# Later residual copy, later weight-low work and turned tokens around a state space mixer and its gated linear

### Which function is being tuned?

```python
def s5_mixer(x, ...):                       # bsz 1, seq 1024, D_MODEL 1024, 64 groups of 16, 64 states
    ...
    _, _, s_re, s_im = lax.associative_scan(
        _ssm_combine, (a_seq_re, a_seq_im, bu_re, bu_im), axis=0)
    y = (jnp.einsum('lbgp,ghp->blgh', s_re, c_re.astype(f32))
         - jnp.einsum('lbgp,ghp->blgh', s_im, c_im.astype(f32)))
    y = y.reshape(bsz, seq, D_MODEL) + d_skip.astype(f32) * x.astype(f32)
    h = jax.nn.gelu(y).astype(x.dtype)
    val, gate = jnp.split(h @ w_glu, 2, axis=-1)
    z = val * jax.nn.sigmoid(gate)
    return (z @ w_out).astype(x.dtype)
```

### Which lines change?

The residual copy is issued after the first quarter's Toeplitz copies have landed, and what needs its end (`powers_in(2)`, the clearing of TP[1], and so the Toeplitz copies of q = 1) stays behind it. `inputs_in(3)` goes ahead of `toeplitz(1)` in the queue; `magnitudes(1)` goes ahead of the wait for the copy; ScalarE does `turned_out(1)` ahead of `kernels(1)`. GpSimd waits for the fourth chain's end before its first `weight_low`. `high` and `low` no longer turn tokens; the linear runs on (t c) order, and VectorE's two products that write the gated parts write them in (c t) order. SyncE issues 6 of the last quarter's 8 stores instead of 4, ScalarE 2 instead of 4. Tiles 0 and 1 of the linear are taken together: blocks 0 to 3 of both, 4 and 5 of both, 6 and 7 of both.

```diff
@@ toeplitz(q), SyncE
-                s.wait_ge(s5_zero, 3 if q == 0 else 5)
+                s.wait_ge(s5_zero, 3 if q == 0 else 6)
@@ S5.sp
             inputs_in(2)
+            inputs_in(3)
             toeplitz(1)
-            inputs_in(3)
...
-                for t in range(CK if q < 3 else CK // 2):
+                for t in range(CK if q < 3 else 6):
@@ S5.pool
             wait_done(g, OdOut.done)
-            g.dma_start(spill, HT).then_inc(spilled, 16)
             OdOut.waits(g, "sq_free", 7)
             g.wait_ge(s5p_in, 112)
             magnitudes(0)
+            g.wait_ge(s5_tp, 16 * CK)
+            g.dma_start(spill, HT).then_inc(spilled, 16)
+            g.wait_ge(s5_vt, 8)
+            magnitudes(1)
             g.wait_ge(spilled, 80)
             g.wait_ge(s5_r, 8)
             powers_in(2)
             nc.gpsimd.memset(TP[1], 0.0).then_inc(s5_zero, 1)
-            g.wait_ge(s5_vt, 8)
-            magnitudes(1)
...
             result_in(2)
+            g.wait_ge(s5_st, 4)
@@ chain
-            v.wait_ge(s5_zero, (4, 6, 7, 8)[q])
+            v.wait_ge(s5_zero, (4, 5, 7, 8)[q])
@@ low(k), high(k)
-                tt(PTA[:, 1, k, :].rearrange("p (c t) -> p c t", t=CK), HT[:, k, :].rearrange("p (t c) -> p c t", t=CK),
-                   PTA[:, 0, k, :].bitcast(F32).rearrange("p (c t) -> p c t", t=CK), ALU.subtract).then_inc(s5_part, 1)
+                tt(PTA[:, 1, k, :], HT[:, k, :], PTA[:, 0, k, :].bitcast(F32), ALU.subtract).then_inc(s5_part, 1)
...
-                nc.scalar.activation(PTA[:, 0, k, :].rearrange("p (c t) -> p c t", t=CK),
-                                     HT[:, k, :].rearrange("p (t c) -> p c t", t=CK), ACT.Identity).then_inc(s5_hi, 1)
+                nc.scalar.activation(PTA[:, 0, k, :], HT[:, k, :], ACT.Identity).then_inc(s5_hi, 1)
@@ S5.act
             kernels(0)
-            kernels(1)
             for q in range(3):
                 S5.turned_out(a, q + 1)
+                if q == 0:
+                    kernels(1)
...
-            for t in range(CK // 2, CK):
+            for t in (6, 7):
                 S5.result_out(a, 3, t)
@@ Glu.pe
-            with p.Fori(0, st.tiles // 4) as it:
-                for j in range(4):
+            src = [PTA[:, 0], PTA[:, 1]]
+            for ks in (range(4), range(4, 6), range(6, 8)):
+                for j in range(2):
+                    if ks[0] == 0:
+                        p.wait_ge(evicted[pair(st, j)], (st.n0 + j) // 2 - 1)
+                    split_tile(p, st, j, 2 * Glu.banks(j), src, 0, T, ks=ks, first=(ks[0] == 0), last=(ks[-1] == 7),
+                               block=(lambda k: p.wait_ge(s5_part, k + 1)) if j == 0 else None, ends=(ks[-1] == 7))
+            p.wait_ge(s5_ye, 16)
+            for j in range(2, 4):
+                p.wait_ge(evicted[pair(st, j)], (st.n0 + j) // 2 - 1)
+                split_tile(p, st, j, 2 * Glu.banks(j), src, 0, T)
+            with p.Fori(0, st.tiles // 4 - 1) as it:
+                for j in range(4, 8):
...
-                    split_tile(p, st, j, 2 * Glu.banks(j), [PTA[:, 0], PTA[:, 1]], 0, T, it, 4,
-                               block=(lambda k: p.wait_ge(s5_part, k + 1)) if j == 0 else
-                               (lambda k: p.wait_ge(s5_ye, 16)) if j == 2 else None)
+                    split_tile(p, st, j, 2 * Glu.banks(j), src, 0, T, it, 4)
@@ Glu.dve
-                u, g = (t.rearrange("p (h t) -> p h t", h=2) for t in (bank2(Glu.banks(2 * b)), SG[b % 2]))
-                hi, lo = (ZP[:, ::-1, q, b, :] for q in range(2))
+                u, g = (t.rearrange("p (t h c) -> p t h c", t=CK, h=2) for t in (bank2(Glu.banks(2 * b)), SG[b % 2]))
+                hi, lo = (ZP[:, ::-1, q, b, :].rearrange("p h (c t) -> p t h c", t=CK) for q in range(2))
```

More of the change, by code:

```diff
@@ L262, in split_tile @@
     def split_tile(p, st, j, bank, srcs, at, width, it=None, tiles=0, ks=range(KB), first=True, last=True,
-                   block=None):
+                   block=None, ends=True):
         p.wait_ge(w_lo, span(st.t0 + j - G0 + 1, it, tiles))
@@ L276, in split_tile @@
                                           start=(first and i + q == 0), stop=(last and k == ks[-1] and q == 2))
-        mm.then_inc(w_done[slot(st, j)], 1)
+        if ends:
+            mm.then_inc(w_done[slot(st, j)], 1)
     def matmul_tile(pe, st, j, n, src, it=None, tiles=0, outs=0, width=T, between=None):
```

### What does the profiler show before the change?

How to read it: one execution, slowest core, us unless ns; L and a number is a source line. 1 busy time by engine, 2 the same in 40 slices (tenths; PEclk the granted TensorE clock), 3 DMA queues, 4 the chain that set the end, 5 groups by cost and what they waited for, 6 DMA issues and landing times.

```text
span 4329.7 us, 51371 instructions
## 1 busy us (share of the span) xinstructions
PE 4069.3 (94%) x20059; PEld 3112.7 (72%) x20059; DVE 2002.5 (46%) x2420; ACT 1271.1 (29%) x1883; POOL 1316.0 (30%) x791
## 2 busy tenths in 40 slices
PE   7999998899999998889999999999999899999998
PEld 5776774458777774568888888876666578888886
DVE  4264662865676775561443233323444554323322
ACT  3222330212222221231332232234444633223222
POOL 1430000021111111112344444434444444444443
PEclk8999999999999999999999999999999999999999
DMA  6111004331222215741223323322000032333333
GB/s 232 39 39 54 0 0 143 139 134 65 73 79 72 71 60 170 178 134 49 88 93 97 98 97 97 101 79 73 21 25 20 20 112 92 97 97 97 97 100 104
DMA packets 118827, 372.02 MB, mean 86 GB/s; under 512 B 18004, under 2 KB 33679, under 8 KB 114896
## 3 DMA queue, kind: packets, MB, share of 16 engines
q1 hardware_dynamic: 98416, 296.12, 21.7%
q0 software_dynamic: 12784, 59.50, 3.8%
q10 hardware_dynamic: 7472, 14.22, 0.9%
HBM read 329.37 MB, written 38.06 MB: 85 GB/s over the span
## 4 chain that ended last, share of the span: by engine, by line
PE 33%; issue 15%; POOL 6%; DVE 1%; ACT 1%; POOLq 0%; DMA 0%; ACTq 0%; DVEq 0%
PE banks L274 22%; PE banks L3086 6%; POOL w_parts L259 6%; PE banks L3160 2%; PE banks L3189 1%; PE banks L3176 1%; DVE arena L3294 1%; PE banks L3167 0%; ACT arena L3215 0%; PE banks L3362 0%; DVE arena L3279 0%; DVE banks L2756 0%; ACT resid L2730 0%; DVE arena L2752 0%; ACT arena L3235 0%
## 5 line engine op out<-in xcount | busy, mean ns | idle before, releaser
L259 POOL TENSOR_TENSOR w_parts<-w_ring,w_parts 128x1024 fp32r<-128x1024 f32 x344 | 837.7, 2436 | 1101.9 <-ACT w_parts L252 1101.9
L274 PE MATMUL banks<-x_high,w_parts 128*128 128x512 f32 x2944 | 912.1, 390 | 0.0
L252 ACT ACTIVATE w_parts<-w_ring 128x1024 fp32r<-128x1024 f32 x344 | 364.5, 1060 | 1289.4 <-PE banks L274 1280.8
L274 PEld LDWEIGHTS banks<-x_high,w_parts 128*128 128x128 f32 x2944 | 552.6, 188 | 116.9 <-issue 2.1
L274 PE MATMUL banks<-x_low,w_parts 128*128 128x512 f32 x1472 | 572.8, 389 | 0.0
L274 PE MATMUL banks<-hidden_high,w_parts 128*128 128x512 f32 x1600 | 482.2, 391 | 6.0 <-POOL w_parts L259 6.0
L3294 DVE TENSOR_TENSOR_SCAN arena<-arena,flags 128x128 f32<-128x128 f32 (+3 forms) x192 | 229.6, 1200 | 285.7 <-ACT arena L3235 284.3
L274 PEld LDWEIGHTS banks<-hidden_high,w_parts 128*128 128x128 f32 x1600 | 301.9, 189 | 71.0 <-POOL w_parts L259 6.8
L2978 DVE TENSOR_TENSOR hidden_high<-banks,gate_temps 128x512 f32 (+1 forms) x88 | 60.8, 691 | 571.9 <-PE banks L274 571.8
L274 PEld LDWEIGHTS banks<-x_low,w_parts 128*128 128x128 f32 x1472 | 276.3, 188 | 58.9 <-issue 1.9
L1227 PE MATMUL banks<-parts_b,w_ring_low 128*128 128x512 f32 x896 | 303.6, 405 | 14.7 <-DVE resid_low L391 9.7
(11 more groups left out here) (456 smaller groups left out, 6468.5 us busy)
## 6 DMA issues: line engine op xcount, KB each, us to landing
w_ring<-in_weights SPq DMA_DIRECT2D x488, 512.0 KB, 3.5
arena<-in_hy_dft SPq DMA_DIRECT2D x11, 1536.0 KB, 6.1
s_cl<-arena POOLq DMA_DIRECT2D x4, 1152.0 KB, 5.4
resid<-in_xT ACTq DMA_DIRECT2D x2, 2048.0 KB, 25.9
resid<-in_xT POOLq DMA_DIRECT2D x1, 4096.0 KB, 13.6
arena<-in_fn_seq POOLq DMA_DIRECT2D x1, 4096.0 KB, 18.3
resid_spill<-resid POOLq DMA_DIRECT2D x1, 4096.0 KB, 12.6
s_e<-arena POOLq DMA_DIRECT2D x4, 1024.0 KB, 5.1
```

The source lines that it names most:

```text
L252: nc.scalar.activation(WP[:, g % 2, 0, :], WR[:, (g % RING) * TILE:(g % RING + 1) * TILE], ACT.Identity).then_inc(w_hi, 1)
L259: nc.gpsimd.tensor_tensor(WP[:, g % 2, 1, :], WR[:, (g % RING) * TILE:(g % RING + 1) * TILE], WP[:, g % 2, 0, :].bitcast(F32), ALU.subtrac ...
L274: mm = nc.tensor.matmul(PS[:, bank + h // H, :], w[a][:, k % KB, :], srcs[b][:, k, at + h:at + h + H], start=(first and i + q == 0), stop= ...
```

### How long did it take before?

| what | us |
|---|---|
| median of 3 runs | 4333.94 |
| the profiled execution, its own time | 4331.79 |
| its span | 4329.7 |
| TensorE busy, mean granted clock | 4069.3 (94%), 0.981 |
| residual copy to DRAM, issue to landing | 19.6 |
| the Toeplitz copies of q = 0: time over which the 8 were issued; of q = 1 | 13.25; 7.18 |
| chain(2), from its first operation to that of chain(3) | 1833.68 to 1855.51 |
| chain(2)'s input matmuls end | 1831.94 |
| last two operations of chain(1), each | 1.23 |
| `high` (L2492), `low` (L2436), each of 8 | 1.98, 1.95 (medians) |
| ScalarE copy L252, VectorE subtract L2677: same shape, untransposed | 1.06, 1.23 |
| last half of the results back from DRAM: first issue of its store, load issued, landed | 1886.6, 1893.0, 1897.8 |
| first block's low part after that; last | 1901.8, 1903.6 |
| tile 1 to tile 2 of the linear (rate of a tile) | 10.88 |
| TensorE idle between the linear and the next stage's block 7 | 1.02 |

### What happened to the run time?

About level: a run takes 0.25% less time than it did.

| | before | changed |
|---|---|---|
| median time, us | 4333.92 (20 runs) | 4323.74 (20 runs) |
| ratio of the times | | 0.9975, 95% interval 0.9969 to 0.9982 |
| span of the profiled execution, us | 4329.7 | 4314.7 |

The kernel is 7.8 to 13.4 us faster (interval times 4333.9). One of the changed kernel's 20 runs took 6857.3 us at a mean granted clock of 0.553, and the ratio leaves it out. The two profiled spans differ by 15.0 us, which is too much: the changed kernel's profile reaches the mixer 5 us sooner, in code that the change doesn't touch. That point wanders from 1769 to 1787 us in the profiles of this study.

The account below looks back on a forecast made before the run. VectorE's four chains were taken to set the time first, then the results' way through DRAM into the gated linear, whose TensorE work sets everything after. 5 + 4 + 8 - 1.5 = 15.5 us gained gave 4318 us, range 4310 to 4327.

Parts of the forecast that it names:

- The later residual copy: At the mixer's start: with the copy later, chains start 8 us earlier, but chain(2) waits some 3 us; net 5 us.
- GpSimd's wait for the fourth chain: At the fourth chain's end: weight work moves behind the chain, two operations no longer take 3.25 us; ends 4 us sooner.
- Two tiles together: In the gated linear: tile 1 ends 9 us earlier against the chain's end, about 1 us idle at tile 2; net 8.
- Parts without the turn give back what the longer stores cost: At the results' way through DRAM: last stores take 1.6 us longer on SyncE, and the untransposed parts give it back.
- VectorE's turned writes: At the linear's end: turned writes cost about 0.7 us each, only the last two show; 1.5 us back.

### Why was the prediction right, and where it was wrong?

The prediction was 4318 us (4310 to 4327) and the kernel took 4323.7, faster as forecast and by 10.2 us instead of the 15.5 of its sum. **The main cause of the gain is that the gated linear's first two tiles are taken together.** Added alone to the kernel before, this moved the end of the linear (the second tile of the stage behind it, counted from the mixer's start) 7.0 us forward, with a ratio of 0.9984; taken out of the changed kernel alone, it cost 9.7 us at the end of the linear's tile 1 and 6.9 at the end of the linear, and left a ratio of 1.0003 (0.9994 to 1.0013), no measurable gain. Two parts make the whole gain: with the two tiles together and GpSimd's wait, and nothing else of the change, the end moved 10.9 us forward and the ratio was 0.9972 (0.9962 to 0.9981). The rest of the change brought nothing that shows: the whole change moved the end 8.2 us.

- *The later residual copy: 8 us won at the first chain, 3 lost at the third, net 5.* This step failed. The first chain did start 7.0 us sooner, but the third waited 8.1 us for its inputs, not 3, and started 1.4 us later than before. The mis-sized term is that wait. In the trace it comes from the second set of Toeplitz copies, whose first took 14.1 us to land instead of 3.3, as the tables that had waited for the late copy, and the inputs put ahead of it in the queue, went through the DMA at the same time (with the copy early and the old queue order it was 3.2 us); from ScalarE, which evicted the turned inputs of that chain only after its wait for these copies; and for 1.7 us from TensorE's clock, 0.69 in the matmuls behind that. With those two evictions swapped the third chain started 6.6 us sooner against the second. Yet in that kernel's one profile the linear's end did not move, as the next late table, a half clock behind TensorE's wait for it and the results' way through DRAM took it back; its times, with a ratio of 0.9967 (0.9956 to 0.9978), leave a gain open. With the copy put back at its early place, and the queue orders that belong to it, the end came 0.8 us sooner than in the changed kernel. The late copy as it stands in the change therefore only moved a wait.
- *GpSimd's wait for the fourth chain: 4 us.* Right. The chain went from its start to the first low part in 19.8 us instead of 23.8, as its last two operations took 1.23 us instead of 3.25; the wait added to the two tiles together was worth 3.9 us at the linear's end. The first low parts did become slower beside the weight work, 1.9 us each against 1.2 alone, and TensorE, busy with the results and then with both tiles, did not wait for them. The Trainium skill, on the page "SBUF — State Buffer", section "Who interferes with whom", says that a VectorE instruction with two SBUF inputs contends with a GpSimd instruction that reads SBUF. The trace agrees: those VectorE operations read two SBUF tiles, and GpSimd's subtracts beside them took 3.06 us each (6.13 for two) against 2.39 alone.
- *Two tiles together: about 9 us at tile 1, 8 net of the wait for tile 2's weights.* Right in mechanism, and near in size: by themselves the two tiles together brought 8.3 us at tile 1's end, gave 1.3 back by the end of tile 2, and so brought 7.0 net. In the changed kernel the stretch from the first low part to tile 1's end took 9.9 us less and 8.6 net, but that holds the untransposed parts too. The work on blocks 0 to 5 was 16.6 us for 72 products and not 15.6.
- *Parts without the turn give back what the longer stores cost.* The parts without the turn were worth something here: with the turn put back alone, tile 1 ended 2.5 us later. The results' way from the last eviction to their landing took 12.1 us instead of 11.2, so 0.9 longer and not 1.6. The split of the stores, 6 and 2 instead of 4 and 4, was not tried by itself.
- *VectorE's turned writes: 1.5 us lost at the linear's end.* Mis-sized: 3.1 us. The turned operations took 2.14 and 2.00 us instead of 1.22 and 1.22, so TensorE's wait grew by 1.6 us, as predicted; but behind a wait of 2.63 us its clock was 0.50 for 1.8 us and 0.89 over the next 6.2, which cost the other 1.5. The prediction had no term for the clock. Gain at the front and loss at the back nearly cancel: with the turn put back, the end came 0.5 us sooner.

Summed with what was measured: 7.0 - 8.4 + 4.0 + 9.9 - 1.3 - 3.1 = 8.1 us (8.4 is from 7.0 sooner to 1.4 later), against 15.5 predicted, and 8.2 at the mark. Both lie within the measured interval of 7.8 to 13.4. The other parts cost 2.7 us beside the two that pay (10.9 less 8.2): 0.8 is the copy's and 0.5 the turn's when undone one at a time, and the remaining 1.4 was not isolated. The kernel with only the two paying parts and the one with only the copy undone differ in nothing but the turn and the split of the stores, and their ends lie 1.9 us apart. All these come from one profile each.

### What carries over to other kernels?

When an engine idles because its operands arrive in pieces, give it a second independent tile on the pieces that are there; this paid 7 us here with or without all the rest. A large copy that is moved later takes along everything that waits for its buffer: look at which small transfers those tables then meet on the DMA, and which in-order engine stands between that wait and the critical chain. And a wait that is removed on a chain can come back at the next late transfer, as in the profile with the swapped evictions.

### What was not expected of the hardware?

After idles of nearly the same length TensorE's granted clock fell or didn't. Behind 2.63 us in the changed kernel it was 0.50, the 1.2 GHz level, for the first 1.8 us, as shown above; behind 2.61 us in the changed kernel without the pair it stayed at 1.00, the 2.4 GHz level:

```profile
2074.00:2076.70 2.70, 0.18 (x1) 0.00 (x0) 2.66 (x2) 0.00 (x0) 0.00 (x0) 1.00 0.00 0
2076.70:2078.00 1.30, 1.21 (x5) 1.03 (x6) 0.25 (x2) 0.21 (x1) 0.00 (x0) 1.00 0.00 0
```

In the changed kernel with the copy early it was 0.80 in the 1.3 us behind an idle of 2.63 us, and 0.81 over the 7.6 us behind that: it fell there too, only later. So such a wait cost its length here, and between nothing and some 1.6 us more.

The turned operations were slower on either side of the exchange. VectorE's subtract took 1.95 us with turned reads and 1.2 without, its product 2.14 with turned writes and 1.22 without, and ScalarE's copy 1.98 with turned reads and 1.0 without.
